# Idle products on TensorE through the opening, and a router that makes the first tile's lists first

## The chip, the cores and the metric

One core of a Trainium2 chip runs the whole program. The metric is device time in microseconds, the median of the runs. The core's engines are TensorE (PE, matrix products; its weight loads are shown apart as PEld), VectorE (DVE), ScalarE (ACT), GpSimd (POOL) and SyncE (SP), whose queue issues most DMAs. They run on their own and wait for each other by semaphores.

## The reference

One layer over 512 prompt tokens and 32 sample tokens, D_MODEL 1024, all in float32. Cut to what matters here:

```python
h = rms_norm(x, norm_mix_g)
z = h @ w_in                                  # pool branch | q | k | v | gate logits
merged = g_pool * (pool_y @ w_pool_branch) + g_attn * (attn @ w_attn_branch)
x = x + merged @ w_out
t = rms_norm(x, norm_ffn_g).reshape(B * T, D_MODEL)
g_sel = argmax(t @ w_router_group + b_router_group)           # 1 of 4 groups
top_v, top_i = top_k(e_logits of that group, 2)               # 2 of its 4 experts
top_w = softmax(top_v) * g_w
for e in range(16):                                           # EXPERT_HIDDEN = 512
    hid = silu(t @ w_expert_gate[e]) * (t @ w_expert_up[e])
    y = y + combine[:, e:e + 1] * (hid @ w_expert_down[e])
out = rms_norm(x + y, final_norm_g)
```

## The kernel before

The 544 tokens are five tiles of 128 rows (the last overlaps). All five engines have programs of their own, written out by hand with their waits; nothing reorders them, so the order in the code is the order on the engine. A float32 product is made of three products of halves (`three`: high x high, high x low, low x high): ScalarE makes the high half of each weight chunk (`wh`), VectorE the low one (`wl`), TensorE multiplies. Weight chunks of 512 KB come over SyncE's queue into `rawA` (4 slots), in the expert stage into `rawM` (24 slots, two experts).

The opening. ScalarE squares the rows of a tile and takes the root, VectorE normalises the tile into `xn` (two buffers; `normalise`, line 1172), TensorE turns it in eight transposes (`turn_rows`, line 1743), ScalarE copies the high half out (`hTh`, line 729), VectorE the low half (`hTl`, line 1183). Between tiles both split the first weight chunks. TensorE turns tiles 0 to 3, then starts on the first projection (`first_columns`), which needs the low half of the first chunk (line 1142).

The router. While the last output products run, the normalised rows `hb` of each tile are written to DRAM (`h_rows`) from GpSimd's queue (lines 610, 612), in the order 0, 1, 2, 4, 3. VectorE then picks group and experts, and makes two one-hot tensors: `slot_hot` (the row of a token in its expert's tile) and `item_hot` (which of the 80 tiles: 16 experts times up to 5 tiles each). TensorE multiplies them to the lists of rows (line 2133), VectorE turns the lists to integers (`idi`, line 1575). GpSimd gathers the rows of item 0 and item 1 from DRAM by these lists (`fetch`, line 591), after `xg` was cleared (line 615) and all `h_rows` writes have landed. VectorE meanwhile makes the weights of the rows (`item_w`, line 1589). TensorE turns the gathered rows (line 2145), multiplies the weights' lists (line 2212), and starts on expert 0 (`item`). VectorE's share before that is `xl`, the low half of the turned rows (line 1656), and the low halves of the first three expert chunks (line 1487); the loop over experts begins with those of chunk 3 (line 1610).

TensorE has products whose result no one reads at several places (`idle_products`, line 2077), counted by `IDLE`. Item 0 uses the first 16 columns of a token's `item_hot`, that is, the first tile of each expert; the second and further tiles of an expert run only if one has more than 128 rows.

## Time and profile before

| what | value |
|---|---|
| time, median of 3 runs | 850.02 us (849.71 to 851.06) |
| the profiled execution | 850.02 us, its span 848.2 us |
| TensorE busy | 814.1 us, 96% of the span |
| VectorE, ScalarE, GpSimd busy | 587.5, 512.1, 87.6 us |
| VectorE's first operation starts | 0.83 us |
| first transpose, first product of the mixer | 9.75, 18.04 us |
| first transpose, first product of expert 0 | 539.16, 541.42 us |
| last product | starts 830.90 us |

Times are counted from the span's start. A row of the timeline gives start, length, engine, line and operation, out<-in, the count of operations merged in it, and in brackets how long the engine had been idle before it and what ended that. PEclk is the clock that was granted to TensorE as a share of 2.4 GHz.

### The profile page before, as it was taken

The page shows a single profiled execution, that of the slowest core. Times are in us where ns is not written, and L with a number is a line of the kernel's source. Part 1 is how long each engine was busy: PE and PEld are TensorE (multiplying, and loading weights), DVE is VectorE, ACT ScalarE, POOL GpSimd, SP SyncE. Part 2 cuts the span into 40 slices and gives each one's busy share as a digit, 9 for nine tenths or more (in the row PEclk, how much of TensorE's full clock was granted, in tenths as well). Part 3 has the DMA queues.
Part 4 walks back from the last instruction along what each step waited for, and adds up shares of the span by engine and source line. Part 5 has one row for each costly group of instructions (what it writes and reads, how often), then busy time and mean ns, then how long its engine had stood idle before and what let it go on. Part 6 is the DMA issues. An engine that isn't in the chain of part 4 may idle for free.

```text
span 848.2 us, 15748 instructions
## 1 busy us (share of the span) xinstructions
PE 814.1 (96%) x5335; PEld 743.1 (88%) x5335; DVE 587.5 (69%) x954; ACT 512.1 (60%) x935; POOL 87.6 (10%) x76
## 2 busy tenths in 40 slices
PE   4999999999999999999999999999999999999991
PEld 4999999999999998999998888788888888888881
DVE  5473332777677768566457127899989999989995
ACT  7343313666566656564634132488888888888884
POOL 0000000000000000000000001222233322233112
PEclk9999999999999999999999999999999999999996
DMA  8632213232133213332335745899999999999924
GB/s 272 144 95 85 78 37 91 81 108 80 38 96 107 70 46 106 102 100 76 99 100 191 271 166 189 271 319 374 380 376 374 365 369 366 369 362 366 340 65 190
DMA packets 135959, 163.54 MB, mean 193 GB/s; under 512 B 18599, under 2 KB 103719, under 8 KB 135914
## 3 DMA queue, kind: packets, MB, share of 16 engines
q1 hardware_dynamic: 129674, 149.53, 52.7%
q0 software_dynamic: 5952, 12.82, 5.3%
q8 instruction: 28, 0.46, 0.2%
q10 hardware_dynamic: 288, 0.59, 0.2%
q14 instruction: 17, 0.14, 0.1%
HBM read 151.61 MB, written 20.12 MB: 202 GB/s over the span
## 4 chain that ended last, share of the span: by engine, by line
PE 50%; DMA 3%; DVE 2%; issue 2%; ACT 1%; POOL 0%; POOLq 0%; ACTq 0%; DVEq 0%
PE ps L1734 15%; PE ps L1736 15%; PE ps L1735 15%; PE ps L2150 2%; DMA sum_rows<-yb,ydn 1%; DMA xg<-sum_rows,idi 1%; PE ps L2172 1%; PE ps L2070 1%; DMA h_rows<-hb 1%; DVE ob L1690 1%; DMA xg<-h_rows,idi 1%; PE ps L2062 0%; PE ps L2103 0%; PE ps L2104 0%; PE ps L2001 0%
## 5 line engine op out<-in xcount | busy, mean ns | idle before, releaser
L1610 DVE TENSOR_TENSOR wl<-rawM,wh 128x1024 fp32r<-128x1024 f32 x189 | 224.1, 1219 | 15.2 <-ACT wh L978 12.5
L978 ACT ACTIVATE wh<-rawM 128x1024 fp32r<-128x1024 f32 x192 | 195.5, 1056 | 6.1 <-PE ps L1736 2.8
L1734 PE MATMUL ps<-hTh,wh 128*128 128x272 f32 (+2 forms) x448 | 131.0, 292 | 2.4 <-DVE wl L1142 1.3
L1736 PE MATMUL ps<-hTh,wl 128*128 128x272 f32 (+2 forms) x448 | 129.5, 289 | 0.0
L1735 PE MATMUL ps<-hTl,wh 128*128 128x272 f32 (+2 forms) x448 | 128.9, 288 | 0.0
L1734 PE MATMUL ps<-wh,xh 128*128 128x256 f32 (+1 forms) x384 | 124.4, 324 | 0.1
L1736 PE MATMUL ps<-wh,xl 128*128 128x256 f32 (+1 forms) x384 | 121.8, 317 | 0.0
L1735 PE MATMUL ps<-wl,xh 128*128 128x256 f32 (+1 forms) x384 | 121.7, 317 | 0.0
L1734 PE MATMUL ps<-wh,hTh 128*128 128x384 f32 x256 | 90.1, 352 | 0.2 <-DVE mA L1251 0.2
L1734 PEld LDWEIGHTS ps<-hTh,wh 128*128 128x128 f32 x448 | 84.3, 188 | 4.0 <-issue 1.8
L1736 PE MATMUL ps<-wh,hTl 128*128 128x384 f32 x256 | 86.3, 337 | 0.0
L1735 PE MATMUL ps<-wl,hTh 128*128 128x384 f32 x256 | 86.0, 336 | 0.0
L1735 PEld LDWEIGHTS ps<-hTl,wh 128*128 128x128 f32 x448 | 84.4, 188 | 0.0
L1736 PEld LDWEIGHTS ps<-hTh,wl 128*128 128x128 f32 x448 | 84.3, 188 | 0.0
L1734 PEld LDWEIGHTS ps<-wh,xh 128*128 128x128 f32 x384 | 72.1, 188 | 9.5 <-issue 3.6
L1736 PEld LDWEIGHTS ps<-wh,xl 128*128 128x128 f32 x384 | 72.4, 188 | 5.8
L1735 PEld LDWEIGHTS ps<-wl,xh 128*128 128x128 f32 x384 | 72.3, 188 | 5.8
L1142 DVE TENSOR_TENSOR wl<-rawA,wh 128x1024 fp32r<-128x1024 f32 (+2 forms) x41 | 47.5, 1167 | 42.4 <-ACT wh L689 42.2
L689 ACT ACTIVATE wh<-rawA 128x1024 fp32r<-128x1024 f32 (+2 forms) x41 | 40.9, 1018 | 44.0 <-PE ps L1736 34.5
L604 POOL DMA_INDIRECT sum_rows<-yb,ydn x15 | 37.7, 2512 | 192.6 <-issue 167.3
L610 POOL DMA_DIRECT2D h_rows<-hb x4 | 2.4, 602 | 522.1 <-DVE hb L1481 522.1
L1734 PE MATMUL ps<-wh,hh 128*128 128x512 f32 x128 | 53.2, 415 | 0.6 <-DVE hl L1625 0.6
(315 smaller groups left out, 1696.4 us busy)
## 6 DMA issues: line engine op xcount, KB each, us to landing
rawM<-in_w_expert_up SPq DMA_DIRECT2D x64, 512.0 KB, 10.3
rawM<-in_w_expert_down SPq DMA_DIRECT2D x64, 512.0 KB
rawM<-in_w_expert_gate SPq DMA_DIRECT2D x64, 512.0 KB
rawA<-in_w_in SPq DMA_DIRECT2D x64, 192.0 KB, 2.9
rawA<-in_w_in SPq DMA_DIRECT2D x20, 512.0 KB, 5.6
rawA<-in_w_attn_branch SPq DMA_DIRECT2D x8, 512.0 KB, 3.5
rawA<-in_w_out SPq DMA_DIRECT2D x8, 512.0 KB, 4.4
x<-in_x_prompt SPq DMA_DIRECT2D x4, 512.0 KB, 6.8
```

What stands on the lines that cost most here:

```text
L604: pool.indirect_dma_start(acc_rows[:, :], bass.IndirectOffsetOnAxis(ap=ydn[:, par:par + 1], axis=0), yb[:, par, :], None, bounds_check=TOK ...
L689: nc.scalar.activation(split_slot(n)[0][:, 0:w], rawA[:, n % RA, 0:w], ACT.Copy).then_inc(hi_done, 1)
L978: nc.scalar.activation(wh[:, (c + 1) % S, :], rawM[:, slot, :], ACT.Copy).then_inc(m_hi, 1)
L1142: V.tensor_tensor(l[:, 0:w], rawA[:, n % RA, 0:w], h[:, 0:w].bitcast(F32), ALU.subtract).then_inc(lo_done, 1)
L1610: V.tensor_tensor(wl[:, sl, :], rawM[:, slot, :], wh[:, sl, :].bitcast(F32), ALU.subtract).then_inc(m_lo, 1)
L1690: V.scalar_tensor_tensor(out=ob[r, t, :], in0=fy[r, t, :], scalar=rsx[r, t:t + 1], in1=gb[r], op0=ALU.mult, op1=ALU.mult).then_inc(f_done, 1)
L1734: T.matmul(out, sh, mh_, start=start, stop=False, **kw)
L1735: T.matmul(out, sh, ml_, start=False, stop=False, **kw)
L1736: return T.matmul(out, sl, mh_, start=False, stop=stop, **kw)
L2070: ins = T.matmul(ps[:, 6 + m, 20 * i:20 * i + 20], h2T[:, 4 * (s % 2) + k, :], wr[:, 4 * m + k, :], start=k == 0, stop=k == 3)
L2150: ins = T.transpose(ps[:, 2 + k // 4, P * (k % 4):P * (k % 4 + 1)], xg[:, par, P * k:P * k + P], id_m)
L2172: ins = T.transpose(ps[:, 4, P * k:P * k + P], hid[:, P * k:P * k + P], id_m)
```

## The change

Six edits. TensorE makes 19 products of a memset operand before the first tile is there, and idle transposes of the identity (2, 3, 8, and then 9) between the tiles and ahead of the first projection. VectorE makes the `item_hot` columns of the first tile of each expert alone, TensorE the lists of these 14 columns, and `idi` is written for them first; the other columns, lists and the rest of `idi` follow behind. The operations on `keep` and `ids` go behind all that (`tail_lists`). GpSimd clears `xg` ahead of the last `h_rows` write. SyncE loads the final norm's row (`gb`) and the two last expert slots only when the first gather has landed. On VectorE the third chunk's low half goes behind `xl`. The counts of idle products in the router change.

```diff
@@ -364,7 +364,8 @@
-        IDLE = (3, 2, 24, 6, 24, 0)
+        IDLE = (3, 2, 24, 8, 5, 0, 9)
+        FIRST = EXPERTS - TAIL
@@ -535,12 +536,12 @@
             start_sums(NT - 1)
             sp.wait_ge(h2_done, NT)
-            sp.dma_start(gb[:], a["final_norm_g"].partition_broadcast(P)).then_inc(gb_in, 16)
             for par in range(2):
                 sp.wait_ge(y_out[par], Y0[par])
+            sp.wait_ge(g_in[0], 16)
             for s in (RM - 2, RM - 1):
                 moe_load(s, 1, s % 12)
-            sp.wait_ge(g_in[0], 16)
+            sp.dma_start(gb[:], a["final_norm_g"].partition_broadcast(P)).then_inc(gb_in, 16)
@@ -605,14 +606,14 @@
             for i, t in enumerate(ORDER):
+                if i == NT - 1:
+                    pool.wait_ge(o_mm, 2 * NT)
+                    pool.memset(xg[:], 0.0).then_inc(xg_clear, 1)
                 pool.wait_ge(h2_done, i + 1)
                 if t < 4:
                     pool.dma_start(h2d[t * P:(t + 1) * P], hb[:, i % 2, :]).then_inc(y_out[i % 2], 16)
                 else:
                     pool.dma_start(h2d[SEQ:TOK], hb[LAST:P, i % 2, :]).then_inc(y_out[i % 2], 16)
-            pool.wait_ge(o_mm, 2 * NT)
-            pool.wait_ge(sel_done, 1)
-            pool.memset(xg[:], 0.0).then_inc(xg_clear, 1)
             pool.wait_ge(xg_clear, 1)
             for par in range(2):
                 pool.wait_ge(y_out[par], Y0[par])
...
+            pool.wait_ge(id_done, 2)
@@ -1150,6 +1152,7 @@
             V.memset(eps[:], EPS).then_inc(eps_done, 1)
+            V.memset(hTh[:, 0, 0:512].bitcast(F32), 1.0).then_inc(eps_done, 1)
...
@@ -1551,9 +1554,7 @@
-            for k in range(2):
-                V.tensor_tensor(item_hot[:, k], ge[:, k].unsqueeze(3).broadcast_to([P, NT, TILE_COLS, EXPERTS]),
-                                oht[:, k].unsqueeze(2).broadcast_to([P, NT, TILE_COLS, EXPERTS]), ALU.mult)
+            V.tensor_tensor(item_hot[:, :, :, 0, :], kt(ge[:, :, :, 0], EXPERTS), oht[:], ALU.mult)
             for k in range(2):
                 ins = V.tensor_tensor(slot_hot[:, k], pk[:, k].unsqueeze(2).broadcast_to([P, NT, P]),
                                       cst[:, C_SLOT:C_SLOT + P].unsqueeze(1).broadcast_to([P, NT, P]), ALU.is_equal)
@@ -1562,17 +1563,16 @@
...
-            place = ps[:, 7, 0:NT * EXPERTS].rearrange("p (t e) -> p t e", t=NT)[:, :, EXPERTS - 1]
...
-            V.tensor_scalar(kept[:], keep[:], float(NO_ROW), None, ALU.add)
             V.tensor_tensor(rt[:, 8:12, :].rearrange("p g t -> p t g"), gl, bc(gmax, EG), ALU.subtract)
             V.tensor_tensor(rt[:, 12, :], m2, m1, ALU.subtract).then_inc(gd_done, 1)
 
             dve.wait_ge(ls_mm, 1)
-            V.tensor_scalar(idi[:, 0:ROWS], ps[:, 4, 0:ROWS], float(NO_ROW), None, ALU.add).then_inc(id_done, 1)
+            V.tensor_scalar(idi[:, 0:FIRST], ps[:, 5, 0:FIRST], float(NO_ROW), None, ALU.add).then_inc(id_done, 1)
+            for k in range(2):
+                ins = V.tensor_tensor(item_hot[:, k, :, 1:, :],
+                                      ge[:, k, :, 1:].unsqueeze(3).broadcast_to([P, NT, TILE_COLS - 1, EXPERTS]),
+                                      oht[:, k].unsqueeze(2).broadcast_to([P, NT, TILE_COLS - 1, EXPERTS]), ALU.mult)
+            ins.then_inc(hot_done, 1)
 
             dve.wait_ge(ge_done, 1)
...
+            dve.wait_ge(hot_done, 3)
...
             ins.then_inc(wgt_done, 1)
 
-            dve.wait_ge(id_done, 1)
-            link(V.tensor_scalar(ids[:], idi[:, ROWS - 1:ROWS], -float(SEQ), 2.0, ALU.add, ALU.mult))
-            V.tensor_scalar(ids[:], ids[:], 1, None, ALU.logical_shift_right).then_inc(ids_done, 1)
+            dve.wait_ge(ls_mm, 2)
+            V.tensor_scalar(idi[:, FIRST:ROWS], ps[:, 5, FIRST:ROWS], float(NO_ROW), None, ALU.add).then_inc(id_done, 1)
+
+            def tail_lists():
+
+                place = ps[:, 7, 0:NT * EXPERTS].rearrange("p (t e) -> p t e", t=NT)[:, :, EXPERTS - 1]
...
+                V.tensor_scalar(kept[:], keep[:], float(NO_ROW), None, ALU.add)
+
+                dve.wait_ge(id_done, 2)
+                link(V.tensor_scalar(ids[:], idi[:, ROWS - 1:ROWS], -float(SEQ), 2.0, ALU.add, ALU.mult))
+                V.tensor_scalar(ids[:], ids[:], 1, None, ALU.logical_shift_right).then_inc(ids_done, 1)
@@ -1648,13 +1661,14 @@
-            m_lo_split(2)
+            tail_lists()
             dve.sem_inc(hid_done, 1)
             for b in range(2):
                 dve.wait_ge(xg_hi, b + 1)
                 ks = slice(4 * b, 4 * b + 4)
                 V.tensor_tensor(xl[:, ks, :], ps[:, 2 + b, :].rearrange("p (k n) -> p k n", k=4), xh[:, ks, :].bitcast(F32),
                                 ALU.subtract).then_inc(xg_lo, 1)
+            m_lo_split(2)
@@ -1743,9 +1757,19 @@
+            def idle_turns(n, bank):
+
+                for _ in range(n):
+                    T.transpose(ps[:, bank, 0:P], id_m, id_m)
+            pe.wait_ge(eps_done, 2)
+            for _ in range(19):
+                T.matmul(ps[:, X_BANKS[0], :], hTh[:, 0, 0:P], hTh[:, 0, 0:512], start=True, stop=True)
             pe.wait_ge(id_in, 16)
             for t in range(NT - 1):
+                idle_turns((0, 2, 3, 8)[t], X_BANKS[t])
                 turn_rows(t)
+            pe.wait_ge(xt_lo, 1)
+            idle_turns(9, X_BANKS[0])
@@ -2130,11 +2154,19 @@
             for k in range(2):
                 pe.wait_ge(hot_done, k + 1)
                 for t in range(NT):
-                    ins = T.matmul(ps[:, 4, 0:ROWS], slot_hot[:, k, t, :],
-                                   item_hot[:, k, t].rearrange("p j e -> p (j e)")[:, TAIL:TAIL + ROWS],
+                    ins = T.matmul(ps[:, 5, 0:FIRST], slot_hot[:, k, t, :], item_hot[:, k, t, 0, TAIL:],
                                    start=(k == t == 0), stop=(k == 1 and t == NT - 1))
             ins.then_inc(ls_mm, 1)
             idle_products(IDLE[4], 2, *slots)
+            pe.wait_ge(hot_done, 3)
+            pe.wait_ge(id_done, 1)
+            for k in range(2):
+                for t in range(NT):
+                    ins = T.matmul(ps[:, 5, FIRST:ROWS], slot_hot[:, k, t, :],
+                                   item_hot[:, k, t].rearrange("p j e -> p (j e)")[:, EXPERTS:TAIL + ROWS],
+                                   start=(k == t == 0), stop=(k == 1 and t == NT - 1))
+            ins.then_inc(ls_mm, 1)
+            idle_products(IDLE[6], 2, *slots)
```

What moves on the engines, at the places of which the prediction speaks. VectorE, from the end of the routing sums to the first `idi`, before:

```order
L1553 TENSOR_TENSOR ge<-pj,cst 128x60
L1555 TENSOR_TENSOR item_hot<-ge,oht 128x480 x2
L1558 TENSOR_TENSOR slot_hot<-pk,cst 128x640 x2
L1563 TENSOR_REDUCE rt<-ps 128x1
L1564 TENSOR_SCALAR over<-rt 128x1
L1566 SCALAR_TENSOR_TENSOR keep<-ps,ra_135 128x5
L1568 SCALAR_TENSOR_TENSOR keep<-keep,cst 128x5
L1570 TENSOR_SCALAR kept<-keep 128x5
L1571 TENSOR_TENSOR rt<-lg,rt 128x5x4
L1572 TENSOR_TENSOR rt<-rt 128x5
L1575 TENSOR_SCALAR idi<-ps 128x80
```

and in the changed program, where its lines are numbered anew (1557 is the small `item_hot`, 1570 the first `idi`, 1572 the rest of `item_hot`):

```order
L1556 TENSOR_TENSOR ge<-pj,cst 128x60
L1557 TENSOR_TENSOR item_hot<-ge,oht 128x10x16
L1559 TENSOR_TENSOR slot_hot<-pk,cst 128x640 x2
L1564 TENSOR_REDUCE rt<-ps 128x1
L1565 TENSOR_SCALAR over<-rt 128x1
L1566 TENSOR_TENSOR rt<-lg,rt 128x5x4
L1567 TENSOR_TENSOR rt<-rt 128x5
L1570 TENSOR_SCALAR idi<-ps 128x14
L1572 TENSOR_TENSOR item_hot<-ge,oht 128x5x80 x2
```

The three operations on `keep` are gone from this stretch, and the 480-column pair has become one of 10x16 ahead of `slot_hot` and two of 5x80 behind the first `idi`. VectorE again, from the last `item_w` to the loop over experts, before:

```order
L1589 SCALAR_TENSOR_TENSOR item_w<-item_hot,wgl 128x480 x2
L1596 TENSOR_SCALAR ids<-idi 128x1
L1597 TENSOR_SCALAR ids<-ids 128x1
L1487 TENSOR_TENSOR wl<-rawM,wh 128x1024
L1656 TENSOR_TENSOR xl<-ps,xh 128x512 x2
L1659 COPY lw<-ps 128x80
L1660 TENSOR_TENSOR lw<-ps,lw 128x80
```

and in the changed program:

```order
L1590 SCALAR_TENSOR_TENSOR item_w<-item_hot,wgl 128x480 x2
L1597 TENSOR_SCALAR idi<-ps 128x66
L1602 SCALAR_TENSOR_TENSOR keep<-ps,ra_135 128x5
L1604 SCALAR_TENSOR_TENSOR keep<-keep,cst 128x5
L1606 TENSOR_SCALAR kept<-keep 128x5
L1609 TENSOR_SCALAR ids<-idi 128x1
L1610 TENSOR_SCALAR ids<-ids 128x1
L1669 TENSOR_TENSOR xl<-ps,xh 128x512 x2
L1490 TENSOR_TENSOR wl<-rawM,wh 128x1024
L1673 COPY lw<-ps 128x80
L1674 TENSOR_TENSOR lw<-ps,lw 128x80
```

Ahead of `xl` (two of 128x512) stand now the second `idi`, `keep` and `ids`, and the third chunk's `wl` has gone behind it. TensorE in the opening of the changed program, where before 32 transposes stood in one row (L1743):

```order
L1766 MATMUL ps<-hTh 128x512 x19
L1757 MATMUL ps<-cst,xn 128x128 x8
L1763 MATMUL ps<-cst 128x128 x2
L1757 MATMUL ps<-cst,xn 128x128 x8
L1763 MATMUL ps<-cst 128x128 x3
L1757 MATMUL ps<-cst,xn 128x128 x8
L1763 MATMUL ps<-cst 128x128 x8
L1757 MATMUL ps<-cst,xn 128x128 x8
L1763 MATMUL ps<-cst 128x128 x9
```

The 19 products are of 512 columns; L1757 is the transpose of a tile, L1763 the idle one.

## Rows read from the trace of the kernel before

**Rows 1.** Waits of TensorE (PE) from 541 us to the end: total, times, longest.

```profile
PE ps L1734 <- DVE hl L1625: 0.6, 1, 0.6
```

**Rows 2.** Timeline, 9 to 19 us: start, us, engine, operation, count, idle before.

```profile
9.75 5.35 PE L1743 MATMUL ps<-cst,xn 128*128 128x128 f32 x24 [9.75 <-DVE xn L1172]
...
11.72 1.03 ACT L729 ACTIVATE hTh<-ps 128x1024 fp32r<-128x1024 f32 x1 [1.15 <-PE ps L1743]
11.79 1.28 DVE L1172 SCALAR_TENSOR_TENSOR xn<-x,rsx,gb 128x1024 f32<-128x1024 f32 x1 [0.72 <-PE ps L1743]
...
15.68 1.10 PE L1743 MATMUL ps<-cst,xn 128*128 128x128 f32 x8 [0.58 <-DVE xn L1172]
...
16.68 1.22 DVE L1142 TENSOR_TENSOR wl<-rawA,wh 128x1024 fp32r<-128x1024 f32 x1
...
18.04 0.36 PE L1734 MATMUL ps<-hTh,wh 128*128 128x256 f32 x1 [1.26 <-DVE wl L1142]
```

**Rows 3.** Weight loads of the transposes in two stretches: duration ns min/median/max, first and last start.

```profile
L1743 PEld LDWEIGHTS ps<-cst,xn x8: 230/230/230, 11.3 to 12.8; 128*128 128x128 f32 x8
...
L1743 PEld LDWEIGHTS ps<-cst,xn x8: 139/142/146, 15.7 to 16.4; 128*128 128x128 f32 x8
```

**Rows 4.** DMA issue at 3.85 us: KB, us to landing.

```profile
rawA<-in_w_in SPq DMA_DIRECT2D x1, 512.0 KB, 10.4
```

**Rows 5.** Stretches of 1 us after the last product: busy time, PEclk, DMA.

```profile
831.00:832.00 1.00, 0.30 (x2) 0.00 (x0) 0.89 (x2) 0.75 (x5) 0.00 (x0) 1.00 0.65 172
...
834.00:835.00 1.00, 0.00 (x0) 0.00 (x0) 1.00 (x1) 1.00 (x5) 0.00 (x0) 0.77 0.30 111
```

**Rows 6.** Chain that ended last, 514 to 545 us: start, us, what.

```profile
528.35 5.54 DMA h_rows<-hb
...
534.80 4.31 DMA xg<-h_rows,idi
```

**Rows 7.** Timeline of VectorE (DVE) around the router lists and expert 0.

```profile
529.60 1.23 DVE L1555 TENSOR_TENSOR item_hot<-ge,oht 128x480 fp32r<-128x480 f32 x2
530.75 1.55 DVE L1558 TENSOR_TENSOR slot_hot<-pk,cst 128x640 fp32r<-128x640 f32 x2
...
533.14 0.24 DVE L1575 TENSOR_SCALAR idi<-ps 128x80 int32<-128x80 f32 x1
...
536.39 1.22 DVE L1589 SCALAR_TENSOR_TENSOR item_w<-item_hot,wgl 128x480 fp32r<-128x480 f32 x2
...
540.48 1.29 DVE L1656 TENSOR_TENSOR xl<-ps,xh 128x512 fp32r<-128x512 f32 x2 [1.49 <-ACT xh L1009]
...
543.08 2.36 DVE L1610 TENSOR_TENSOR wl<-rawM,wh 128x1024 fp32r<-128x1024 f32 x2 [0.88 <-issue]
```

**Rows 8.** Timeline of TensorE (PE), same place.

```profile
532.93 5.70 PE L2077 MATMUL ps<-slot_hot 128*128 128x512 f32 x24
539.16 1.09 PE L2145 MATMUL ps<-cst,xg 128*128 128x128 f32 x8 [0.53 <-DMA xg<-h_rows,idi]
540.01 1.33 PE L2212 MATMUL ps<-item_w,slot_hot 128*128 128x160 f32 x10
541.42 0.50 PE L1734 MATMUL ps<-wh,xh 128*128 128x512 f32 x1
```

**Rows 9.** Timeline of GpSimd (POOL): the first two gathers.

```profile
534.80 1.09 POOL L591 DMA_INDIRECT xg<-h_rows,idi  x1 [4.07 <-DMA h_rows<-hb]
536.19 1.18 POOL L591 DMA_INDIRECT xg<-h_rows,idi  x1 [0.30 <-issue]
```

**Rows 10.** DMA issues, three answers (whole span; at 528 us; at 536 us): us to landing.

```profile
h_rows<-hb POOLq DMA_DIRECT2D x4, 512.0 KB, 3.0
...
gb<-in_final_norm_g SPq DMA_DIRECT2D x1, 512.0 KB, 4.5
...
xg<-h_rows,idi POOLq DMA_INDIRECT x1, 3.4
```

**Rows 11.** Timeline of SyncE's queue: two expert slots loaded.

```profile
533.90 0.80 SPq L512 DMA_DIRECT2D rawM<-in_w_expert_down  x2
```

8 lines of the change are left out of this document (4 added, 4 removed).

## The prediction

> **What bounds the kernel now.** I read the waits of TensorE first. From the first products of the mixer to the last expert it is almost never idle, and from 541 us to its end it waits once, for 0.6 us [rows 1]. So a microsecond by which the first product of the mixer, or the first product of expert 0, starts earlier moves everything behind it, unless a DMA with a fixed time comes in between. The end of the program hangs on the last expert and moves along. I then read the timelines of the two places where TensorE waits for others, which are the two that the change touches.
>
> The opening. The transposes of tile 0 start at 9.75 us, when VectorE has normalised the tile. ScalarE sits idle for 1.15 us before it evacuates them (11.72) and VectorE for 0.72 us before it may overwrite an xn buffer (11.79) [rows 2]. From there both work without a gap until wl of the first weight chunk (VectorE, 16.68), for which the first product waits (18.04) [rows 2]. The transposes are slow: eight weight loads start over 1.5 us, 0.21 us apart and 230 ns each, and the eight of tile 3 are 0.10 us apart and 142 ns each [rows 3]. That ratio is the one of the two clocks, 1.2 and 2.4 GHz; I go by it, since the clock column has no change on record this early.
>
> The router. The chain goes from the last tile's h_rows write (528.35, 5.54 us) to the first gather (534.80, 4.31 us) and from there to the first transpose of expert 0 [rows 6]. The lists (idi) are written at 533.14 to 533.38 [rows 7], half a microsecond before the write lands at 533.89: the write decides, and the lists come close behind. Expert 0's first product starts at 541.42 [rows 8].
>
> **The opening, worked out.** Nineteen 512-column products fill the time before the transposes. Their operand is a memset of 512 columns; VectorE starts at 0.83 us (table above) and needs some 0.65 us for 512 columns (half of xl's 1.29 [rows 7]), so they start at about 1.5 us. At the low clock a 512-column product takes twice its 0.24 us (5.70 us for 24 [rows 8]), so all 19 are done by 1.5 + 19 x 0.47 = 10.4 us at worst. The clock rose in the old run somewhere between 12.8 and 15.7 us, 3 to 6 us after the transposes began [rows 2, 3]; with work from 1.5 us on it should rise between 4.5 and 7.5, and the products then end between 7.5 and 9.0. The idle stretch until 9.75 is at most 2.3 us. After the last product of the program (about 831.3) the clock still holds for some 3 us and falls at 834.5 (half of the stretch at 1.00 and half at 0.50 make the 0.77) [rows 5], so I expect it up at 9.75.
>
> Tile 0 then takes 8 x 0.10 instead of 8 x 0.21: 0.85 us less. ScalarE gains 0.85 and VectorE the whole of its idle 0.72, and the chain to wl runs on VectorE: **0.7 us**. Next late would be the weight chunk: its DMA lands at 3.85 + 10.4 = 14.25 [rows 4], ScalarE's copy of it (some 1.05 us) is then done at 15.3, and VectorE, which started on it at 16.68, wants it at 16.0: hidden, with 0.7 us in hand. The extra transposes between tiles (2, 3, 8 and 9 of them, 0.10 us each) lie in gaps: VectorE needs 1.28 us for each tile and TensorE 0.85, so 0.2 us fits before tile 1; tile 2 is ready at 11.07 + 1.28 = 12.35 (TensorE free at 11.9, 0.3 us to fill) and tile 3 at 15.68 - 0.7 = 14.9 [rows 2] (free at 13.2, 0.85 us to fill); the last nine start at 15.8 and are done 0.5 us before wl. Bounds: 0.85 at best; nothing if the clock isn't up; a loss is the slow rival below.
>
> **The router, worked out.** Four edits, one after the other on the path.
>
> 1. The gain row (gb, 512 KB) leaves SyncE's queue at 528.08, where it ran beside the last h_rows write. The four large h_rows writes have a median of 3.0 us, the last 5.54, and gb in the same stretch 4.5 [rows 6, 10]. Alone, I take 3.0: landed at 531.4 instead of 533.9. Bounds 3.0 and 5.54. The POOL memset of xg moves from behind this write to the idle time before it; no one waits for it there.
> 2. The lists of the first tile need 160 columns of item_hot instead of two times 480. The two took 1.15 us start to start [rows 7]; a third of one is about 0.24. Three small operations on keep leave the stretch too, but there VectorE only waits for the products. So idi comes 0.9 us earlier, and it is smaller: done at 532.4 instead of 533.38. The lists now decide, not the write.
> 3. The gather followed its releaser by 0.91 us (533.89 to 534.80) [rows 6]; so it starts at 533.3. It took 4.31 us beside two 512 KB expert loads which SyncE issued at 533.90 [rows 6, 11]; those now wait until the gather has landed. The second gather, whose traffic came behind them, took 3.4 [rows 10]. I take 3.4: landed at 536.7 instead of 539.11. Bounds 3.4 and 4.31 (536.7 and 537.6).
> 4. TensorE: five idle products (1.2 us), then from about 533.5 the rest of the lists (five such products took 0.63 us, from 532.30 to 532.93 [rows 7, 8], so ten some 1.15), nine more idle ones (2.1 us): free at about 536.8, with no gap like the 3 us above. Transposes from 536.8.
>
> Then three things must meet before expert 0. TensorE: the weight products after transposes and after item_w. VectorE did item_w until 536.39 + 1.22 = 537.61 [rows 7]; its list of work before that is the same length (the 2 x 400 columns of item_hot that were put off fill what the keep operations and the wait left), so 537.5 again. Products at 537.6, and 1.41 us to the first product of the expert (540.01 to 541.42 [rows 8]): 539.0. VectorE: second idi, the keep operations and ids, some 0.9 us more, so xl starts at 538.4 and half of its 1.29 us later (539.1) the expert can start; the gather alone would allow xl at 536.8 + 1.32 = 538.1 (539.16 to 540.48 [rows 7, 8]). So expert 0 starts at **539.1 instead of 541.42, 2.3 us earlier**, and what is late last is VectorE's queue, no longer a DMA.
>
> The third chunk's wl is now behind xl instead of ahead of it. At 1.2 us (two took 2.36 [rows 7]) it runs from 539.6 to 540.8, and TensorE wants it at 539.1 + 2.8 = 541.9 (a chunk is six products of 0.24 us): hidden, with 1.1 us in hand. The fourth chunk's comes at about 542.1 to 543.3 (before 543.08 [rows 7]), wanted at 543.3: I charge **0.1 us**. SyncE's refills of expert slots start 2 to 3 us earlier too, with one more 512 KB load ahead; a slot is wanted again 24 chunks, or over 30 us, later, so this is hidden.
>
> Sum: 0.7 + 2.3 - 0.1 = 2.9 us. The profiled execution took 850.02 us at a span of 848.2 and is itself the median of the runs, so **847.1 us**.
>
> **One rule against it.** The second gather, issued while VectorE ran item_w, took 1.18 us on GpSimd against 1.09 for the first [rows 9], so 0.1 us is what VectorE beside it has cost here. The Trainium skill (SBUF — State Buffer, "SBUF: two separate sides") says that VectorE and GpSimd share a port pair as an exclusive lock and that descriptors of a GpSimd DMA are starved while VectorE holds it. By that the new gather, which starts just behind two wide item_hot operations, could lose up to one of them, 0.5 us. The row says 0.1 and I add nothing.
>
> **The rivals.**
> - *The DMAs stay as slow as they were* (14%). If the last write keeps its 5.54 us, the gather starts at 534.8, lands at 538.2, and the expert starts 2.26 us later, at 540.5: 0.9 us gained, 1.6 with the opening, 848.4 us. For it: the rows show gb beside the slow write, not that gb made it slow. Against it: gb and the memset, all that ran beside it, are both gone. If only the gather keeps 4.31, it is 1.5 + 0.7: 847.8, within my main case.
> - *The opening gives nothing* (14%): the clock falls back before 9.75, or the idle transposes fill the gaps badly. 847.8 us.
> - *The opening loses* (5%): the clock is still low until tile 3, so 24 real and 13 idle transposes at 0.21 run back to back and tile 3 is turned at about 19.3, and the nine after it end at 21.2. The first product comes 3.2 us later than at 18.04. Against the router's 2.2 that gives 851.0 us. It decides from a loss of 2.2 us on, that is, only if the clock is low to the end of tile 3, and in the old run it was up by 15.7.
> - *The change doesn't reach the end* (5%): expert 0 starts earlier, but its first chunks wait for wl and SyncE for slots until the lead is used up. 849.5 to 850. Against it: TensorE's only wait in the expert stage is 0.6 us.
> - *More than I count* (6%): ScalarE's 0.85 counts in the opening, and the gather comes under 3.4 and VectorE's small operations shrink: 846.0.
>
> **The numbers.** Main case 56%, 847.1 with 846.5 to 847.9 of its own. The range 846.2 to 848.9 adds the first two rivals and leaves out some 15%. What a measurement can tell from no change is 0.2%, 1.7 us, so 848.3 and below is faster: the main case, the second rival, half of the first and the last one make 0.82. Same 0.14: the rest of the first and the case that doesn't reach the end. Slower 0.04.
>
> **What would show it.** Right: ScalarE's hTh at 10.9 instead of 11.72 and the first product at 17.3; the last h_rows write in 3 us. With the opening's 0.7 taken off, as the new trace will have them: idi done at 531.7, the first gather at 532.6 and landed at 536.0, expert 0 at 538.4. Wrong: weight loads of 230 ns at 9.75; the write still at 5 us with gb gone, or the gather waiting for the write; new waits of TensorE for wl in expert 0; any wait of TensorE between 20 and 500 us that grew by what the opening gained.

## The result: 4.3 us faster, more than the range allowed

| | before | changed |
|---|---|---|
| median of six runs | 850.0 us (849.4 to 851.1) | 845.7 us (845.4 to 846.6) |
| profiled execution, span | 850.0, 848.2 | 845.4, 843.6 |
| ratio of the times | | 0.9949, interval 0.9939 to 0.9959 |

I had forecast 847.1, with 846.2 as the lower end. Two later comparisons gave 846.3 against 850.4 and 846.1 against 850.6: by the medians the gain is 4.1 to 4.4 us (by the ratios, 0.9962 and 0.9937, 3.2 and 5.4, with overlapping intervals).

The opening, timeline of TensorE of the changed kernel (start, us, engine, operation, count, idle before), to be read against [rows 2, 3]:

```profile
1.51 7.48 PE L1766 MATMUL ps<-hTh 128*128 128x512 f32 x19 [1.51 <-DVE hTh L1155]
9.70 1.07 PE L1757 MATMUL ps<-cst,xn 128*128 128x128 f32 x8 [0.71 <-DVE xn L1175]
...
15.85 1.15 PE L1763 MATMUL ps<-cst 128*128 128x128 f32 x9
17.28 0.36 PE L1748 MATMUL ps<-hTh,wh 128*128 128x256 f32 x1 [0.28 <-DVE wl L1144]
```

The 19 products run from 1.51 to 9.0, the clock is up for the first transposes, and the first product starts at 17.28 instead of 18.04: 0.76 us.

The router, DMA issues of the changed kernel at 527.7 and 532.7 (us to landing last), then its engines, against [rows 6 to 11]:

```profile
h_rows<-hb POOLq DMA_DIRECT2D x1, 512.0 KB, 2.9
...
xg<-h_rows,idi POOLq DMA_INDIRECT x1, 3.2
```

```profile
527.68 0.56 POOL L614 DMA_DIRECT2D h_rows<-hb  x1 [8.64 <-DVE hb L1484]
532.69 1.09 POOL L592 DMA_INDIRECT xg<-h_rows,idi  x1 [4.45 <-DVE idi L1570]
...
531.55 0.17 DVE L1570 TENSOR_SCALAR idi<-ps 128x14 int32<-128x14 f32 x1 [0.38 <-PE ps L2157]
531.63 1.05 DVE L1572 TENSOR_TENSOR item_hot<-ge,oht 128x400 fp32r<-128x400 f32 x2
...
537.59 1.29 DVE L1669 TENSOR_TENSOR xl<-ps,xh 128x512 fp32r<-128x512 f32 x2
538.80 1.22 DVE L1490 TENSOR_TENSOR wl<-rawM,wh 128x1024 fp32r<-128x1024 f32 x1
...
536.05 1.04 PE L2177 MATMUL ps<-cst,xg 128*128 128x128 f32 x8
536.85 1.33 PE L2244 MATMUL ps<-item_w,slot_hot 128*128 128x160 f32 x10
538.52 0.49 PE L1748 MATMUL ps<-wh,xh 128*128 128x512 f32 x1 [0.35 <-DVE xl L1669]
```

The write lands in 2.9 us, the lists decide (the gather's releaser is now idi), the gather takes 3.2 us, and expert 0 starts at 538.52 with TensorE waiting 0.35 us for VectorE's xl. That is 2.90 us earlier than 541.42. The lead is carried in full: the last turn of gathered rows starts at 806.5 instead of 809.5.

Behind that turn the two part. From there to the end of the span (I call it the tail) the kernel before takes 38.7 us, the changed one 37.1. All that I missed lies in these 1.6 us. GpSimd's last issues, first of the kernel before and then of the changed one:

```profile
836.09 1.38 POOL L656 DMA_INDIRECT out_y_prompt<-ob,kept  x1 [11.05 <-DVE ob L1690]
838.14 1.88 POOL L662 DMA_INDIRECT out_y_prompt<-yb,idi  x1 [0.68 <-issue]
840.32 0.98 POOL L664 DMA_INDIRECT out_y_sample<-yb,ids  x1 [0.30 <-issue]
841.60 0.98 POOL L656 DMA_INDIRECT out_y_prompt<-ob,kept  x1 [0.31 <-issue]
842.88 0.98 POOL L656 DMA_INDIRECT out_y_prompt<-ob,kept  x1 [0.30 <-issue]
```

```profile
832.73 1.38 POOL L658 DMA_INDIRECT out_y_prompt<-ob,kept  x1 [11.46 <-DVE ob L1704]
834.41 0.99 POOL L664 DMA_INDIRECT out_y_prompt<-yb,idi  x1 [0.30 <-issue]
835.71 0.98 POOL L666 DMA_INDIRECT out_y_sample<-yb,ids  x1 [0.30 <-issue]
836.99 0.98 POOL L658 DMA_INDIRECT out_y_prompt<-ob,kept  x1 [0.30 <-issue]
838.27 0.98 POOL L658 DMA_INDIRECT out_y_prompt<-ob,kept  x1 [0.31 <-issue]
```

The last of them sets the end, 5.3 us behind it in both. The second one, the scatter of the last expert's rows, waits for SyncE's write of the second final tile, which lands 3.4 us after its issue before and 2.6 after it now (the rows stand below). That issue and VectorE's last operation, before and then changed:

```profile
833.94 0.34 SPq L572 DMA_DIRECT2D out_y_prompt<-ob  x1
...
837.87 1.29 DVE L1690 SCALAR_TENSOR_TENSOR ob<-fy,rsx,gb 128x1024 f32<-128x1024 f32 x1
```

```profile
830.58 0.34 SPq L573 DMA_DIRECT2D out_y_prompt<-ob  x1
...
834.50 1.28 DVE L1704 SCALAR_TENSOR_TENSOR ob<-fy,rsx,gb 128x1024 f32<-128x1024 f32 x1
```

Before, the write lands 0.8 us later, so the scatter starts at 838.14, 0.27 us behind the start of VectorE's operation, and takes 1.88 us. In the changed kernel it starts 0.09 us ahead of that operation and takes 0.99. Waiting and length together: 1.25 us. The other 0.4 lies in the scatter and gather of sums ahead of it (7.4 + 7.1 us to landing before, 6.1 + 8.0 changed).

### The profile page after: what moved, and what is told of

Its sections match the earlier page's. It is cut to its first block, busy times and chain, and to the rows that moved or that the text cites. A ratio compares the mean times of both kernels' runs of the same rounds, so it can differ in the third digit from the quotient of the medians.

```text
span 843.6 us, 15839 instructions
## 1 busy us (share of the span) xinstructions
PE 821.1 (97%) x5378; PEld 748.1 (89%) x5378; DVE 588.7 (70%) x957; ACT 512.7 (61%) x935; POOL 87.6 (10%) x76
## 4 chain that ended last, share of the span: by engine, by line
PE 52%; DVE 3%; DMA 2%; issue 1%; ACT 1%; POOLq 0%; POOL 0%; ACTq 0%
PE ps L1748 15%; PE ps L1750 15%; PE ps L1749 15%; PE ps L2182 2%; PE ps L2094 1%; DMA xg<-sum_rows,idi 1%; PE ps L2101 1%; PE ps L2204 1%; DMA sum_rows<-yb,ydn 1%; PE ps L2086 0%; PE ps L2127 0%; PE ps L2128 0%; PE ps L2025 0%; DVE wl L1144 0%; PE ps L1953 0%
```

## The experiments

Each is timed against the kernel before on its own chip; "ratio" is to that. A session's medians of the kernel before lay between 849.7 and 850.6, so medians of two sessions are compared only to within some 0.9 us, and better each by its distance to the kernel before. Rows (starts, landings, lengths) are those of one profiled execution of each kernel.

### One part of the change alone

**e1_opening** is the kernel before with the memset, the 19 products and the idle transposes.

> The kernel before with the opening's idle products and idle transposes alone. By the forecast's term: first product of the mixer at 17.3 instead of 18.04, expert 0 0.7 us earlier, total 850.0 - 0.7 = 849.3 us. Theory P (the part of the gain that I missed, 1.3 to 1.7 us, sits behind the last expert and belongs to how GpSimd's late output scatters meet VectorE's last operations, a matter of phase that each program hits or misses): the tail from the last turn of gathered rows to the end is either near the 38.1 us of before or near the 36.4 us of the changed kernel, so 849.3 or 847.8. Theory R (the missed part comes from the router edits): the tail stays at 38.1 and the total is 849.3.

849.68 us against 850.37, ratio 1.0000 (0.9989 to 1.0011). First product at 17.26, but expert 0 at 541.56: the write of h_rows still took 5.5 us and the first gather 5.3 instead of 4.3. The opening's lead was gone at the router, in the first gather, which took 1.0 us longer than in the kernel before.

**e2_router** is the changed kernel without the opening's edits.

> The changed kernel without the opening's products and transposes: router, loads and memset as changed. By the forecast's terms: expert 0 2.2 us earlier than before, 847.8 us. Theory R: the tail is the changed kernel's 36.4 us and the total 846.4. Theory P: the tail is either of the two, total 847.8 or 846.4.

848.16, ratio 0.9978 (0.9965 to 0.9991). Expert 0 at 539.08, 2.3 us earlier as worked out. The profiled execution has a tail of 37.0 us; it is the fastest of eight that spread from 846.4 to 849.7.

**e3_loads** moves the three loads in SyncE's queue, and nothing else:

```diff
-            sp.dma_start(gb[:], a["final_norm_g"]...)
             for par in range(2):
                 sp.wait_ge(y_out[par], Y0[par])
+            sp.wait_ge(g_in[0], 16)
             for s in (RM - 2, RM - 1):
                 moe_load(s, 1, s % 12)
-            sp.wait_ge(g_in[0], 16)
+            sp.dma_start(gb[:], a["final_norm_g"]...)
```

> The kernel before with SyncE's order alone changed: the final norm's row and the two last expert slots are loaded behind the first gather; lists and memset as before. If gb beside it made the last h_rows write slow, that write takes 3.0 us instead of 5.54; then the lists (533.4) release the gather at 534.3, it takes 3.4 us and lands at 537.7, but the 24 idle products hold TensorE until 538.6: expert 0 about 0.5 us earlier, total 849.5. If gb was not the cause, the write still takes 5 us and only the gather shrinks from 4.3 to 3.4: again held by the idle products, 849.5 to 849.6. The trace tells the two apart, not the time.

849.11, ratio 0.9992 (0.9982 to 1.0001). The write took 2.9 us with GpSimd's memset still behind it: gb made it slow. The gather took 3.3. Expert 0 at 540.61.

**e4_lists** is the rest of the router's edits, with SyncE's queue as before.

> The kernel before with the router's lists in the new order and the memset moved, but SyncE's order as before (gb beside the last h_rows write, two expert loads beside the first gather). If gb made the write slow: it still takes 5.5 us, the first lists are ready 1 us before it lands and wait for it, the gather takes 4.3: expert 0 within 0.2 us of 541.4, total 849.8 to 850. If the memset on GpSimd made it slow: the write takes 3 us, the gather starts 1.5 us earlier, total 848.5.

852.31, ratio 1.0022 (1.0011 to 1.0033): slower. The write keeps 5.6 us and decides, so the early lists gain nothing: in the profile expert 0 starts 523.35 us behind the first product, against 523.38 before. That profile is of an execution of 850.87, and it doesn't show what the other 1.4 us of the median are. Eight of the twelve executions took 852.0 to 853.5 at a mean granted clock of 0.988 to 0.990, and four took 850.2 to 850.9 at 0.992. TensorE idles for 2.27 us ahead of the first transpose of expert 0 here, against 0.53 before, which is where the clock could fall, but no profile of a slow execution shows it. The two router edits need each other: 0.8 us at expert 0 for the loads alone, nothing for the lists alone, 2.3 together.

### Is the short tail an accident, and what is the slow scatter

**e5_again** is the changed kernel once more.

> The changed kernel once more, in another session, since in the first experiments the opening alone gave 0.7 us and the router alone 2.2, together the 2.9 that I had forecast and not the 4.3 that the whole change gave in its own comparison. Theory P (an accident of phase in the tail): the gain over the kernel before is 4.3 us only where the write of the second final tile by SyncE lands in 3.0 us or less and GpSimd's scatter of the last expert's rows then takes 0.99 us; in a session where some executions miss it, the gain is between 2.9 and 4.3 in the median. Theory R (the router edits shorten the tail themselves): 4.3 again, ratio 0.9949 within 0.001. In both the first product is at 17.3, expert 0 at 538.5.

846.33 against 850.41, ratio 0.9962 (0.9949 to 0.9976). The write landed in 2.6 us, the scatter took 0.99. The gather of sums took 9.0 us and VectorE waited 0.99 for it.

**e6_hold**, the kernel before:

```diff
 pool.indirect_dma_start(o["y_prompt"][0], ..., yb[:, 0, :], ...)
+pool.sem_inc(y_gone, 1)
...
+dve.wait_ge(y_gone, 1)
 final_rows(4)
```

> The kernel before, with one wait added: VectorE holds its last multiplication of the final norm until GpSimd has issued the scatter of the last expert's rows. Theory L (the 1.88 us of that scatter are VectorE's 1.29 us operation, which had started 0.27 us before it and which it had to sit out): the scatter takes 0.99 us, GpSimd's last issue comes 0.9 us earlier than at 842.88 although VectorE finishes 1.3 us later, and the time falls by 0.9, to about 849.1 against 850.0. Rival S (the scatter was slow for a reason of its own, its rows or the write it waited for): it stays at 1.88, the last issue stays at 842.9 and the time is the same.

850.23, ratio 1.0005 (0.9992 to 1.0018). It didn't do what I meant: the semaphore rose when the scatter was handed over, not when it was done, and VectorE started at 837.68, ahead of the scatter at 837.85. The scatter took 1.98 us, which speaks for neither theory by itself, but it ended 0.87 us behind VectorE's operation, as in the kernel before (0.86).

**e7_twice**, the changed kernel with a second wide operation ahead of the last.

> The changed kernel, with one operation added on VectorE: a second multiplication of 128 x 1024 ahead of its last one, into a buffer that is no longer read, so that VectorE is busy from 834.5 to 837.0 without a gap to speak of instead of to 835.8. Theory L: the scatter at 834.41 still gets in first (0.99 us), but the next one, for out_y_sample at 835.71, starts inside VectorE's work and takes 1.5 to 2.2 us instead of 0.98; the end comes 0.6 to 1.2 us later. Rival S: each scatter takes 0.98 and, since the last tile is released at 837.95, ahead of the 838.27 at which its scatter starts now, the time is the same.

845.87, ratio 0.9952 (0.9939 to 0.9964). Every scatter took 0.98, so by my numbers this went to rival S. But VectorE's operations started at 834.98 and 836.18 and the scatters at 834.88 and 836.17: both at a seam, so the run didn't test what I wanted.

**e9_shift** puts a half-sized operation there instead, which moves the seam:

```diff
+V.scalar_tensor_tensor(out=yb[:, 1, 0:512], in0=fy[:, FINAL[4], 0:512], ...)
 final_rows(4)
```

> The changed kernel, with one operation of half the size (128 x 512) added on VectorE ahead of its last one, into a buffer that is no longer read. In the run with a whole one added, each scatter happened to start at the seam between two operations of VectorE (836.17 against 836.18) and took 0.98 us. Now the last operation starts about 0.6 us earlier than there, so the scatter for out_y_sample starts in the middle of it. Theory L (a scatter that starts inside an operation of VectorE is done only 0.87 us after that operation ends, as 1.88, 1.98 and 1.23 us did): it takes 1.4 to 1.8 us instead of 0.98, and GpSimd's last issue and the time come 0.5 to 0.8 us later. Rival S (a scatter is slow only behind a late write): 0.98 and no change of the time.

846.91, ratio 0.9957 (0.9942 to 0.9973). Timelines of VectorE and GpSimd:

```profile
835.71 0.75 DVE L1730 SCALAR_TENSOR_TENSOR yb<-fy,rsx,gb 128x512 f32<-128x512 f32 x1
836.38 1.28 DVE L1704 SCALAR_TENSOR_TENSOR ob<-fy,rsx,gb 128x1024 f32<-128x1024 f32 x1
...
835.62 0.99 POOL L664 DMA_INDIRECT out_y_prompt<-yb,idi  x1 [0.30 <-issue]
836.91 1.60 POOL L666 DMA_INDIRECT out_y_sample<-yb,ids  x1 [0.30 <-issue]
```

The same scatter, with no DMA to wait for, takes 1.60 us when it starts 0.53 into the operation, and it ends at 838.51, 0.85 us behind the operation's end at 837.66. Theory L holds, rival S falls: this scatter is slow without a late write.

**e8_spwait**, the changed kernel with SyncE's write held:

```diff
-sp.wait_ge(f_done, j + 1)
+sp.wait_ge(f_done, (1, 3)[j])
```

> The changed kernel, with SyncE's write of the second final tile held until VectorE has done the third (831.81 instead of 830.55), so that it lands 1.3 us later, as it lands 0.8 us late in the kernel before. Theory L: GpSimd's scatter of the last expert's rows starts at about 835.2, inside VectorE's last operation (834.50 to 835.78), takes 1.4 us, and the end comes 1.25 us later, some 847 us. Rival S: it takes 0.99 and the end comes 0.8 us later.

847.07, ratio 0.9967 (0.9955 to 0.9979). The scatter started at 836.69, inside VectorE's operation of 835.76, took 1.23 us, and ended 0.87 behind it: a late write does cost the wait for VectorE as well. By the median alone, 0.74 us over e5_again of the same session, rival S would have been nearer; the rows decide, since from the first scatter's start to the last issue it is 6.79 us here and 5.54 in the changed kernel, the 1.25 of theory L. This profile shows something else too. The 19 products ended at 7.7, TensorE idled for 2.5 us, and although the first transposes still ran fast, the clock was at half from 11.75 to 15.2: the first product came at 17.95, and the opening's lead was gone.

**e10_halves**, the kernel before with the last operation in two halves of 512 columns.

> The kernel before, with VectorE's last multiplication of the final norm done in two halves of 512 columns. Theory L: the scatter of the last expert's rows, which starts some 0.3 us after it, gets in at the seam and takes 1.25 us instead of 1.88; the time falls by 0.6, to 849.6 by a before of 850.2. Rival S: 1.9 us as before and no change.

850.40, ratio 1.0000 (0.9988 to 1.0012). In the profile the scatter met the seam (839.34) and took 0.99 instead of 1.88; the median shows nothing of the 0.6 us, which is as much as its interval can hide. The write took 3.8 us there. The mechanism is confirmed, the gain isn't. In this execution the clock also fell at the router, at 532.6, behind a wait of TensorE for slot_hot that the kernel before has too (e10_halves, then the kernel before; busy time of PE, PEld, DVE, ACT, POOL, PEclk, DMA share, GB/s):

```profile
534.00:535.00 1.00, 1.00 (x3) 0.77 (x3) 0.83 (x6) 0.73 (x2) 0.52 (x1) 0.50 0.55 102
```

```profile
534.00:535.00 1.00, 1.00 (x6) 0.84 (x5) 0.86 (x5) 0.96 (x2) 0.20 (x1) 1.00 0.34 33
```

The 24 idle products took 7.26 us instead of 5.70, and expert 0 started at 542.08.

### Two tries at a better tail

**e11_fy**, the changed kernel with the last sum tile's load held until the gather of sums has landed.

> The changed kernel, with SyncE's load of the last of the five sum tiles (512 KB, read by ScalarE only at 831.2) held until the last gather of sums has landed. That gather took 7.1 to 9.0 us in the profiles, beside 2.2 MB of such loads, and VectorE waited for it for 0 to 0.99 us. Theory: it lands in 6 to 7 us, VectorE never waits for it, and the median falls by 0.3 to 0.6 us against the changed kernel. Rival: the gather is as slow as it is beside the first four loads, which are issued ahead of it, and the held load arrives late for ScalarE: same or up to 1 us slower.

The gather landed in 6.5 us, VectorE never waited, and the median is 846.25, ratio 0.9948 (0.9933 to 0.9963), against 845.7 to 846.3 for the changed kernel: no gain.

**e12_both**, the same with VectorE's last three wide operations cut at column 672.

> The changed kernel with that load held and VectorE's last three wide multiplications cut at column 672, so that the seams fall just behind the starts of GpSimd's scatters. Theory L: the first of the five scatters takes 1.0 us instead of 1.38, the last issue comes 0.3 to 0.4 us earlier, and with the gather's 0.3 to 0.6 the kernel is 0.6 to 1.0 us faster than the changed one. Rival S: the cuts give nothing or lose 0.1 us.

846.40, ratio 0.9951 (0.9935 to 0.9967). The first scatter took 1.03 instead of 1.38, as forecast, but the next two 1.34 and 1.20, since they missed the seams. No version beats the changed kernel.

### What makes the write and the sums' scatter slow

The queue of instruction transfers gave the lead. DMA view of the 3.6 us from the write's issue, of the kernel before and then of the changed one (busy tenths of the DMA engines in 40 slices; queue, packets, MB, share; the write's landing last):

```profile
DMA  0000600006897989989987961010110130000000
...
q8 instruction: 1, 0.02, 1.7%
...
out_y_prompt<-ob SPq DMA_DIRECT2D x1, 512.0 KB, 3.4
```

```profile
DMA  0000000000989979899998982000000003000000
...
out_y_prompt<-ob SPq DMA_DIRECT2D x1, 512.0 KB, 2.6
```

and the 0.4 us ahead of the write's issue in the changed kernel:

```profile
q8 instruction: 1, 0.02, 15.3%
```

Before, a 16 KB transfer runs 0.3 us behind the write's issue (the lone 6), and when the write's data are through, a few packets follow one by one (1010110); changed, it ran 0.4 us ahead, and there are no stragglers.

**e13_late** holds the write in the kernel before, as e8_spwait did in the changed one.

> The kernel before, with SyncE's write of the second final tile held until VectorE has done the third (1.27 us later), so that the 16 KB transfer of instructions, which began 0.35 us behind its issue, is now some 0.9 us ahead of it. Theory F (that transfer, on one of the DMA engines that the write needs too, makes the write late): the write lands in 2.6 to 3.0 us instead of 3.4; the scatter behind it then starts at about 838.6, is done 0.87 us after VectorE's last operation as before, at 840.0, and the time is the same within 0.1 us although the write was issued 1.3 us later. Rival G (the write is slow in this kernel for another reason): 3.4 us again, the scatter starts at 839.4, behind VectorE, and takes 0.99, and the time is 0.4 us longer.

850.36, ratio 0.9997 (0.9984 to 1.0010). The transfer fell 0.84 us ahead of the write, which landed in 2.8 us, and the scatter ended 0.87 us behind VectorE's operation. Theory F.

**e14_router** and **e15_again**, side by side.

> The changed kernel without the two edits of the opening, as in e2_router, beside the whole change in one session. Theory R (the short tail comes with the router edits): 0.8 us over the whole change, 3.4 below the kernel before (e2_router's median gave 2.2, with executions in two clusters, 846.4 to 847.6 and 848.8 to 849.7). Theory P (accident of phase): between 0.8 and 2.5 us over the whole change, depending on how many executions fall in the upper cluster. First product at 18.0, expert 0 at 539.1, tail behind the last turn of gathered rows 37.0 us.

> The changed kernel a third time, for the comparison with e14_router. 845.7 to 846.4 us by its two sessions so far; first product at 17.3, expert 0 at 538.4, write of the second final tile in 2.6 us, scatter of the last expert's rows in 0.99.

848.51, ratio 0.9973 (0.9961 to 0.9985), and 846.13, ratio 0.9937 (0.9919 to 0.9955). The opening is worth 2.4 us here, though its first product gains 0.5 to 0.75. Part of that may be the clock: six of e14_router's twelve executions have a mean granted clock of 0.989 to 0.991, none of e15_again's six is below 0.992, and against the other six of e14_router (median 848.0) the opening is worth 1.9. This time the router alone had a long tail (38.8: sums' scatter 7.2 us, write 3.6, last rows' scatter 1.68). So the router edits don't make the tail short by themselves, and theory R falls.

**e16_short**, **e17_short**: the opening's instructions without its work, in the changed kernel and in the one before.

```diff
+pe.wait_ge(eps_done, 2)
+for _ in range(41):
+    T.matmul(ps[:, X_BANKS[0], 0:16], hTh[:, 0, 0:P], hTh[:, 0, 0:16], ...)
 pe.wait_ge(id_in, 16)
 for t in range(NT - 1):
-    idle_turns((0, 2, 3, 8)[t], X_BANKS[t])
     turn_rows(t)
```

> The changed kernel with the opening's 41 extra products of TensorE replaced by 41 products of 16 columns, all ahead of the first transpose. They are done by about 3 us, so the clock isn't up for the transposes and the first product stays at 17.9 to 18.0, as in e14_router; but TensorE's program has as many instructions as in the whole change. Theory C (what shortened the tail is that the transfers of instructions fall elsewhere, since the program is longer): a transfer at about 532.7 us instead of 544, the scatter of sums in 6.1 us, the write of the second final tile in 2.6 to 3.0, GpSimd's scatter of the last expert's rows in 0.99, tail 37.1 to 38.0, and a median 1.2 us or more below e14_router's, about 847. Rival P (accident of phase): as e14_router, 848.5 us with a long tail in half of the executions.

846.84, ratio 0.9962 (0.9950 to 0.9974). The short products took until 10.4 us, longer than I thought, and put the first product at 18.60, 0.7 us later than in e14_router. Its tail is 37.2, the transfer at the router came at 534.1 and the sums' scatter took 6.3 us, as theory C has it. The time supports it less firmly. The median is 1.7 us below e14_router's, but that was another session: against the kernel before of its own session e16_short gains 2.9 us and e14_router 2.1, and the intervals of the ratios overlap. Six executions within 0.7 us (846.6 to 847.3) speak against a rival P with half of them slow.

> The kernel before with the same 41 products of 16 columns. Theory C: transfers as in e1_opening, a scatter of sums of 5.9 to 6.1 us instead of 7.1 to 7.5; whether the end gains depends on where the transfer at the last write falls (in e1_opening it still hit it), so -1.2 to 0 us against the kernel before. Rival P: the same time and a scatter of 7 us.

851.05, ratio 1.0013 (1.0004 to 1.0022). The sums' scatter took 6.1 us and the tail 37.8, 0.9 shorter than before, but in front of it the kernel lost more: 0.6 us at the first product, some 1.5 behind it in the profile, where this execution was at half clock from 19.0 to 22.4, and the first gather took 5.2 us, as in e1_opening (5.3). Those two are the only kernels that have the longer program on the old queue order. What exactly slows that gather I haven't shown.

**e18_fewer**, the changed kernel without the 22 idle transposes.

> The changed kernel without the 22 idle transposes of the opening; the 19 products stay. Is the clock still up at 9.75 us, and held to the first product? By the changed kernel's trace the products bring it up and the transposes only fill gaps of 0.2 to 0.9 us: first product at 17.3, expert 0 at 538.5. Rival: with gaps left open the clock falls back before the weights, first product at 17.8 to 18.0. Theory C adds: 44 instructions fewer bring the transfers of instructions 3 to 6 us later than in the changed kernel, and if one then meets the scatter of sums, it takes 6.4 to 7.5 us again and the time is 0.5 to 1.5 us longer.

847.60, ratio 0.9972 (0.9963 to 0.9981): 2.1 us faster than the kernel before of its session, where the whole change had gained 4.1 to 4.4 in its own. The first product starts at 17.30, as expected, but its stretch of 1 us shows the clock at half (busy time of PE, PEld, DVE, ACT, POOL, PEclk, DMA share, GB/s; e18_fewer, then changed):

```profile
17.30:18.30 1.00, 1.00 (x5) 1.00 (x6) 1.00 (x1) 1.00 (x2) 0.00 (x0) 0.50 1.10 379
```

```profile
17.30:18.30 1.00, 1.00 (x9) 1.00 (x9) 1.00 (x1) 1.00 (x2) 0.00 (x0) 1.00 1.09 375
```

Products of 256 columns follow each other in 0.21 us instead of 0.12 until 20.0: half of those 2.7 us would be 1.35, and the last h_rows write is 1.2 us later (528.89 against 527.68). All twelve executions have a mean clock of 0.989 to 0.991. So both of my rivals on the opening were half right: the idle transposes don't move the first product, they keep the clock for the products behind it. At the router the transfer fell 4 us later, as theory C has it; in the tail it met nothing, and the tail is 37.1.

The kernel before loses its clock at the same place in part of its executions. The profile of e13_late, which is the kernel before up to the last write, shows it (first line; second, the kernel before in the same stretch):

```profile
18.00:19.00 1.00, 1.00 (x5) 1.00 (x6) 1.00 (x1) 1.00 (x2) 0.00 (x0) 0.50 1.05 312
```

```profile
18.00:19.00 1.00, 0.96 (x8) 0.99 (x9) 1.00 (x1) 1.00 (x2) 0.00 (x0) 1.00 1.04 313
```

There expert 0 starts 524.91 us behind the first product instead of 523.38. Of ten profiles without the 19 products three show such a fall ahead of expert 0 (e13_late, e17_short, e10_halves); of nine with the whole opening one does (e8_spwait). How often it happens can't be counted from the times, since the mean clock also hangs on when it falls in the tail. But of 113 executions of the kernel before 52 have a mean granted clock of 0.991 or less and a median of 851.3 us, the other 61 one of 849.6, and all 17 of the changed kernel have 0.992 or more. So part of what the opening gains in the medians may be this, and the times alone don't tell it from the tail's part.

### All profiles together

Transfer of 16 KB nearest behind or ahead (-) of the issue, and us to landing, for the sums' scatter and for the write of the second final tile; then the last rows' scatter, and the tail. "long program" has the opening's 41 products or their short stand-ins; e18_fewer has 19.

| kernel | sums: transfer | landing | write: transfer | landing | rows' scatter | tail |
|---|---|---|---|---|---|---|
| before | 4.9 | 7.4 | 0.3 | 3.4 | 1.88 | 38.7 |
| e3_loads | 4.7 | 6.9 | 0.3 | 3.4 | 1.92 | 38.5 |
| e4_lists | 3.2 | 7.5 | 0.6 | 3.6 | 1.68 | 38.9 |
| e6_hold | 3.2 | 7.1 | 0.4 | 3.9 | 1.98 | 39.0 |
| e10_halves | 4.9 | 7.4 | 0.4 | 3.8 | 0.99 | 38.5 |
| e13_late | 3.7 | 7.3 | -0.8 | 2.8 | 1.22 | 38.8 |
| e14_router | 5.1 | 7.2 | 0.2 | 3.6 | 1.68 | 38.8 |
| e2_router | 3.2 | 6.4 | -0.2 | 3.0 | 0.99 | 37.0 |
| long: e1_opening | -5.7 | 5.9 | 0.2 | 3.4 | 1.88 | 38.3 |
| long: e17_short | -5.7 | 6.1 | -1.5 | 2.6 | 0.99 | 37.8 |
| long: e16_short | 0.5 | 6.3 | -0.4 | 3.2 | 0.99 | 37.2 |
| long: changed | 0.4 | 6.1 | -0.4 | 2.6 | 0.99 | 37.1 |
| long: e5_again | -1.8 | 6.0 | -1.7 | 2.6 | 0.99 | 38.0 |
| long: e15_again | -5.2 | 6.1 | -0.6 | 2.6 | 0.99 | 37.2 |
| long: e8_spwait | -1.9 | 6.1 | -2.5 | 2.8 | 1.23 | 38.9 |
| e18_fewer | 0.6 | 6.1 | -0.2 | 2.9 | 0.99 | 37.1 |

The other four (e7, e9, e11, e12) read like the changed kernel. The sums' scatter, whose data move some 3 to 6 us behind its issue, takes 6.4 to 7.5 us where a transfer falls in that stretch and 5.9 to 6.3 elsewhere; the write takes 3.4 to 3.9 us with a transfer within 0.6 us behind its issue and 2.6 to 3.2 elsewhere. For the write e13_late moved the one against the other on purpose; for the sums' scatter it is these rows alone, since in every kernel with a slow one the opening's 41 products, or their stand-ins, are missing as well. At the router the same transfer (the 23rd of 28) comes at 532.8 in the changed kernel, at 534.1 in e16_short and 536.9 in e18_fewer, and at 544 in the two without the opening. The first of them comes at 26 to 27 us in the kernels without the 41 products, at 22.2 in e18_fewer and at 19.4 to 21.5 with them: I read from this that the queue (q8) loads TensorE's program. The Trainium skill (Runtime: NRT & Kernel Launch, "Instruction fetch mechanics") says that each engine's instructions come in blocks of 16 KB by DMA while it runs, and calls the cost of a block's boundary mostly hidden. The first agrees with these rows; the second doesn't where the block shares DMA engines with a transfer on the path.

## Why the prediction was wrong

1. *The opening, 0.7 us.* Right: 0.76 at the first product, with eight transposes in 1.07 us from 9.70. Its idle transposes I had costed only as gaps filled; e18_fewer shows that without them 1.2 us are lost behind the first product. No term stood for it that the clock could fall there, as in e13_late, or that it could fall after it was up at 9.75, as in e8_spwait: in the two profiles compared it did neither.
2. *The write without gb, 3.0 us.* Right, 2.9; e3_loads shows that gb alone was the cause.
3. *Lists, gather, TensorE's queue.* With the opening taken off I had idi done at 531.7, the gather at 532.6 and landed at 536.0, expert 0 at 538.4; measured 531.72, 532.69, 535.9, 538.52. VectorE's xl was last, as forecast. The sum for the expert stage, 3.0 us, came out at 2.90.
4. *0.1 us for the fourth chunk.* TensorE's waits from 541 us on are the old one, so nothing:

```profile
PE ps L1748 <- DVE hl L1638: 0.6, 1, 0.6
```

5. *"The end of the program hangs on the last expert and moves along."* This is the step that failed. I never read the tail's rows. The chain there runs through two DMAs of 6 to 9 us, a write of 2.6 to 3.9, and five issues of GpSimd one behind another, and it doesn't move as a block. With the longer program of TensorE a 16 KB transfer no longer fell into the first of these DMAs (0.4 us less for the scatter and gather of sums together), the next one came ahead of the write and not behind its issue, and with the write landing 0.8 us sooner GpSimd got ahead of VectorE's last operation (1.25 us): 1.6 us that no term of my sum stood for. That the next one comes ahead of the write isn't owed to the longer program alone: in e1_opening, which has it, the transfer still fell 0.2 us behind the issue. My sum for the rest was exact in the profiled executions: 850.0 less 2.9 is 847.1, and 1.6 less gives 845.5 against 845.4.
6. *The rule that I costed at nothing.* I had taken the row's 0.1 us for GpSimd beside VectorE over the Trainium skill's exclusive lock (SBUF — State Buffer, "SBUF: two separate sides"). For the gather this came out (1.09 us), but it started at 532.69, just as item_hot ended (531.63 + 1.05): it never met the lock. And the row that I took for the price had been read off at a late start. Ahead of the item_w that I quoted [rows 7] stands another pair:

```profile
535.24 1.23 DVE L1589 SCALAR_TENSOR_TENSOR item_w<-item_hot,wgh 128x480 fp32r<-128x480 f32 x2
```

It ends at 536.47. The second gather [rows 9] started 0.28 us ahead of that and ended at 537.37, 0.90 behind it: the 0.1 us was the rule met at its cheap end. In the tail the rule holds. Nine scatters started 0.17 to 0.93 us inside an operation of 128 x 1024 (1.22 to 1.98 us, e9_shift's 1.60 among them), and each ended 0.85 to 0.88 us behind that operation's end. In e16_short one started only 0.02 us inside (836.30 against 836.28) and took 0.99, so the first hundredths don't count. Even the 1.38 us of the first scatter fit: 834.11 is 0.9 behind 833.19, the end of VectorE's operation.

What stays open: why the transfer at the write's issue, some 11 us behind the first load of the sums, falls ahead of it or behind it from one execution to the next (e2_router and e14_router are the same kernel); how much of the gain in the medians is the tail's and how much the clock's in the opening and at the router; and the slow first gather of e1_opening and e17_short.

## What to carry over

An end that "moves along" is a term of the sum like any other: read the rows from the last product to the last DMA, and list which of them have a fixed time, which wait for which, and which start within a few tenths of another engine's operation. Where GpSimd issues DMAs beside wide operations of VectorE, the start of the one against the start of the other decides about up to 1.0 us each, so forecast them with both values. And inert instructions aren't free of effect: 41 products far ahead moved the blocks of the program that are loaded 500 and 800 us later. From e14_router to e16_short the tail became 1.6 us shorter while the first product came 0.7 us later. Last, look at the granted clock of every profile before comparing two of them: five of twenty here show a fall in mid-program that costs 0.7 to 1.5 us and often belongs to the execution as much as to the edit.

## What the hardware showed that I had not expected

- A late DMA can cost more than it is late: the write's 0.8 us became 1.25 us at the end, since the scatter behind it then started inside VectorE's operation.
- Beside a 16 KB instruction transfer a 512 KB write took 3.4 to 3.9 us instead of 2.6 to 3.2, and a scatter of 128 rows 6.4 to 7.5 instead of 5.9 to 6.3, though the transfer is a thirtieth of the write's size.
- 41 products of 16 columns took 8.9 us (1.51 to 10.4), more than 19 of 512 columns (7.48).
- TensorE's clock fell to half in the middle of five of the twenty profiled executions, each time during a wait of TensorE of 1.2 to 2.5 us or up to 1.5 us behind it. Of two executions with the same code up to there, one had it and the other didn't (17.8 us in e13_late, 532.6 in e10_halves, neither in the kernel before).
- A semaphore raised behind an indirect DMA in GpSimd's code was seen by VectorE 0.17 us ahead of that DMA's start (e6_hold).
